# Delta-rule sample states fetched during the scans, update products over 32-row groups, decays on ScalarE, stores per group, and a shorter gate block

**Profile.** One profiled execution on the slowest core, in us unless ns is written; L12 is line 12 of the kernel. 1 busy time (PEld: TensorE's weight loads), 2 busy tenths in 40 slices (PEclk: granted clock), 3 DMA queues, 4 the chain that ended last, 5 costly groups with the idle time before them and its releaser, 6 DMA issues. The chain is left out here.

```text
span 3037.6 us, 50132 instructions
## 1 busy us (share of the span) xinstructions
PE 2850.9 (94%) x20343; PEld 2650.0 (87%) x20343; DVE 2338.1 (77%) x3051; ACT 1151.9 (38%) x1700; POOL 663.3 (22%) x452
## 2 busy tenths in 40 slices
PE   7989999999975888779998999999999999999998
PEld 6948889999864778548888999999999999999998
DVE  6149997996745675478867889898898888888887
ACT  4231222224743111434235555555555333333332
POOL 4553344683620432433320000000000000000000
PEclk9999999999997999789999999999999999999999
DMA  5543334687953000465435566666668865555543
GB/s 192 146 135 99 96 105 142 195 284 231 316 175 132 1 1 1 135 164 154 136 104 157 164 186 195 188 201 189 192 193 269 279 207 197 192 175 201 181 161 108
DMA packets 503491, 499.72 MB, mean 165 GB/s; under 512 B 33898, under 2 KB 439050, under 8 KB 501365
## 3 DMA queue, kind: packets, MB, share of 16 engines
q1 hardware_dynamic: 464400, 423.53, 45.6%
q0 software_dynamic: 12928, 42.02, 3.9%
q10 hardware_dynamic: 25936, 30.98, 2.9%
HBM read 381.13 MB, written 116.52 MB: 164 GB/s over the span
## 5 line engine op out<-in xcount | busy, mean ns | idle before, releaser
L3753 PE MATMUL om_ps<-om_hc,om_ring 128*128 128x272 f32 x5376 | 681.1, 290 | 9.2 <-issue 7.7
L3753 PEld LDWEIGHTS om_ps<-om_hc,om_ring 128*128 128x128 f32 x5376 | 680.0, 189 | 10.4 <-issue 7.8
L3770 PE MATMUL om_ps<-om_hc,om_ring 128*128 128x272 f32 x5376 | 680.7, 290 | 3.5 <-DVE om_ring L3802 2.7
L3770 PEld LDWEIGHTS om_ps<-om_hc,om_ring 128*128 128x128 f32 x5376 | 679.7, 189 | 4.4 <-DVE om_ring L3802 3.3
L4003 ACT ACTIVATE om_ring<-om_late 128x1024 fp32r<-128x1024 f32 x301 | 318.7, 1059 | 384.7 <-PE om_ps L3770 263.8
L3802 DVE TENSOR_TENSOR om_ring<-om_late,om_ring 128x1024 fp32r<-128x1024 f32 x301 | 366.0, 1220 | 72.1 <-ACT om_ring L4003 71.8
L598 PEld LDWEIGHTS pm_ps<-h,w_ring 128*128 128x128 f32 x2688 | 350.6, 190 | 14.4 <-issue 13.5
L598 PE MATMUL pm_ps<-h,w_ring 128*128 128x280 f32 x2688 | 355.2, 294 | 5.1 <-issue 4.1
L538 POOL TENSOR_TENSOR w_ring<-w_raw,w_ring 128x1024 fp32r<-128x1024 f32 (+2 forms) x102 | 232.7, 2302 | 284.0 <-ACT w_ring L641 283.9
L4003 ACT ACTIVATE om_ring<-om_raw 128x1024 fp32r<-128x1024 f32 x155 | 164.1, 1059 | 203.0 <-PE om_ps L3770 133.7
L624 PE MATMUL pm_ps<-w_ring,h 128*128 128x512 f32 (+2 forms) x1152 | 236.5, 364 | 2.7 <-PEq L2765 2.7
(11 more groups left out here) (601 smaller groups left out, 3923.2 us busy)
## 6 DMA issues: line engine op xcount, KB each, us to landing
hid_scratch<-om_x SPq DMA_DIRECT2D x64, 952.0 KB, 7.4
om_hc<-hid_scratch SPq DMA_DIRECT2D x56, 1088.0 KB, 11.4
w_raw<-in_w_in SPq DMA_DIRECT2D x112, 512.0 KB, 4.2
om_late<-in_w_up SPq DMA_DIRECT2D x85, 512.0 KB, 4.9
om_late<-in_w_down SPq DMA_DIRECT2D x85, 512.0 KB, 5.3
om_raw<-in_w_up SPq DMA_DIRECT2D x43, 512.0 KB, 5.1
om_raw<-in_w_down SPq DMA_DIRECT2D x43, 512.0 KB, 5.2
ao_raw<-in_w_out SPq DMA_DIRECT2D x32, 384.0 KB, 3.9
```

The source lines that it names most:

```text
L3753: last = pe.matmul(ps[:, bank_of(q, idx), 0:HM], f32r(ring[:, n % SLOTS, a, P * k:P * (k + 1)]), f32r(hc[:, c, b, k, :]), start=(idx in (0 ...
L3770: last = pe.matmul(ps[:, bank_of(q, idx) + i, 0:HM], w, f32r(hc[:, slot, b, GJ * half + j, :]), start=(idx in (0, 1, 3) and j == a == b == 0),
```

**Starting point.**

| What | us |
|---|---|
| median of three runs (lowest, highest) | 3047.25 (3041.87, 3054.38) |
| span of the profiled execution, its own time from the first to the last instruction | 3037.6 |
| `scans` | 986 to 1226.8 |
| `scans_tail` | 1226.8 to 1325.9, 99.1 |
| `gate_and_norm` | 1325.9 to 1347.2, 21.3 |

**Computes.**

```python
# ssd_chunk_scan
S_new = Sf * jnp.exp(cum[:, -1])[:, :, None, None] + jnp.einsum('bshn,bshp->bhpn', bc * w_end, xdt)
...
# gdn_chunk_scan
rhs = vc * bc[..., None] - jnp.einsum('bhik,bhkv->bhiv', kc * (bc * jnp.exp(cum))[..., None], Sf)
u = lax.linalg.triangular_solve(lower, rhs, left_side=True, lower=True, unit_diagonal=True)
...
S_new = Sf * jnp.exp(last)[..., None] + jnp.einsum('bhjk,bhjv->bhkv', kc * jnp.exp(last - cum)[..., None], u)
```

**Modification.** In words:

- The eight fetches of delta-rule states move from the head of the tail to the end of SP's list in `scans`. They go into tiles 0 and 1 of `tm`, which both scans have left after their second item; six waits in front of them see to that. The turned SSD states (`s_smp`) and the tail's `z` go to tiles 2 and 3 instead.
- `b_own` and `u_own` hold four samples instead of eight. Rows 0 to 31 hold the tokens of samples 0 to 3 and rows 32 to 47 those of samples 4 to 7, picked by `member4`. An update product takes one group of 32 rows, so even products use rows 0 to 31 and odd ones rows 32 to 63. `u_own` has a buffer for each head.
- The decay is a ScalarE Copy with a scale for each 128 x 128 state, in place, ahead of the sum: 48 for the SSD states, in two parts, and 48 for the delta rule. VectorE adds four products at a time. Four banks of PSUM are used in turn.
- The transposes of `sT` wait for the end of the SSD loop. States are stored per pair of heads (SSD) and per head (delta rule) as the loops go on.
- The tail's Silu (ScalarE) and its product with the norm (GpSimd) move from `gate_and_norm` to the end of `scans_tail`. In `gate_and_norm` VectorE makes the low parts of the weights, last in its list, and ScalarE makes their high parts later. GpSimd has no work there.

```diff
 def scans:  @block.sync
             sp.dma_start(level[1][:, :], consts["c_level_tail"]).then_inc(p["level_in"], 16)
+            sp.wait_ge(p["turned"], 2 * HC)
+            sp.wait_ge(s["x_ready"], 4)
+            sp.wait_ge(s["skip_ready"], 2)
+            sp.wait_ge(s["s_done"], 2)
+            sp.wait_ge(d["wk_ready"], 2)
+            sp.wait_ge(d["r_ready"], 2)
+            for b in range(DB):
+                sp.dma_start(sample_states(sb)[:, b], dram["state_gdn"][0, b].rearrange("h k v -> k h v")
+                             ).then_inc(p["samples_in"], 16)
...
 def scans_tail:  @block.sync
-            for b in range(DB):
-                sp.dma_start(st_smp[:, b], dram["state_gdn"][0, b].rearrange("h k v -> k h v")).then_inc(d["loaded"], 16)
...
+            for q in range(6):
+                sp.wait_ge(s["upd_out"], 2 * q + 2)
+                sp.dma_start(dram["ssm_sample"][0, :, 2 * q:2 * q + 2].rearrange("b r p n -> (r p) b n"), s_nat[:, :, q, :]
+                             ).then_inc(saved, 16)
...
-            sp.wait_ge(s["upd_out"], 12)
-            for b in range(DB):
-                sp.dma_start(nat(dram["ssm_sample"][0, b]), s_nat[:, b]).then_inc(saved, 16)
+            for h in range(HC):
+                sp.wait_ge(d["upd_out"], 2 * h + 2)
+                sp.dma_start(dram["gdn_sample"][0, :, h].rearrange("b k v -> k b v"), st_smp[:, :, h, :]).then_inc(saved, 16)
...
  @block.tensor, ssd
-                    if x >= 2:
-                        pe.wait_ge(s["upd_out"], x - 1)
-                    pe.matmul(e_ps[x % 2][:, :, :], xdtw[:, P * q:P * (q + 1)], b_own[:, q // 3, 4 * half:4 * half + 4, :],
+                    rows = rows_of_half(half)
+                    if x == 2:
+                        pe.wait_ge(s["s_ready"], 1)
+                    if x >= 4:
+                        pe.wait_ge(s["upd_out"], x - 3)
+                    pe.matmul(e_ps[x % 4][:, :, :], xdtw[rows, P * q:P * (q + 1)], b_own[rows, q // 3, :, :],
                               start=True, stop=True).then_inc(s["upd"], 1)
-                pe.wait_ge(s["s_ready"], 1)
+                pe.wait_ge(s["upd_out"], 12)
...
  @block.scalar, ssd
+                act.wait_ge(s["turned"], 24)
+                act.wait_ge(s["el_ready"], 2)
+                for q in range(6):
+                    for b in range(DB):
+                        act.activation(s_nat[:, b, q, :], s_nat[:, b, q, :], ACT.Copy, scale=el_nat[:, q, b:b + 1]
+                                       ).then_inc(s["decayed"], 1)
+                    if q == 2:
+                        yield
                 act.wait_ge(s["sT_turned"], 1)
...
  @block.scalar, delta
+                act.wait_ge(kq_used, HC)
+                for h in range(HC):
+                    for b in range(DB):
+                        act.activation(st_smp[:, b, h, :], st_smp[:, b, h, :], ACT.Copy, scale=sb["el"][:, 5 + b, 12 + h:13 + h]
+                                       ).then_inc(d["decayed"], 1)
+                act.wait_ge(tg["z_tail"], 32)
+                act.activation(z_tail[:, 0:2 * DBm], z_tail[:, 0:2 * DBm], ACT.Silu).then_inc(tg["silu"], 1)
...
  @block.vector, delta (ssd alike)
+                    now = st_smp[:, 4 * half:4 * half + 4, h, :]
                     dve.wait_ge(d["upd"], x + 1)
-                    for j in range(4):
-                        b = 4 * half + j
-                        now = st_smp[:, b, h, :]
-                        last = dve.scalar_tensor_tensor(out=now, in0=now, scalar=sb["el"][:, 5 + b, 12 + h:13 + h],
-                                                        in1=a_ps[x % 2][:, j, :], op0=ALU.mult, op1=ALU.add)
-                    last.then_inc(d["upd_out"], 1)
+                    dve.wait_ge(d["decayed"], 4 * (x + 1))
+                    dve.tensor_tensor(now, now, (*a_ps, *c_ps)[x % 4][:, :, :], ALU.add).then_inc(d["upd_out"], 1)
```

More of the change, by code:

```diff
@@ L1694, in delta @@
             def delta():
-                pe.wait_ge(d["loaded"], 128)
                 for h in range(HC):
@@ L1727, in delta @@
                     h, half = divmod(x, 2)
+                    rows = rows_of_half(half)
                     pe.wait_ge(d["own_ready"], h + 1)
-                    if x >= 2:
-                        pe.wait_ge(d["upd_out"], x - 1)
-                    pe.matmul(a_ps[x % 2][:, :, :], wk[:, h, :], u_own[:, h % 2, 4 * half:4 * half + 4, :],
+                    if x == 2:
+                        pe.wait_ge(d["st_ready"], 1)
+                    if x >= 4:
+                        pe.wait_ge(d["upd_out"], x - 3)
+                    pe.matmul((*a_ps, *c_ps)[x % 4][:, :, :], wk[rows, h, :], u_own[rows, h, :, :],
                               start=True, stop=True).then_inc(d["upd"], 1)
@@ L1798, in ssd @@
             def ssd():
+                for half in range(2):
+                    rows = slice(32 * half, min(TAIL, 32 * (half + 1)))
+                    dve.tensor_copy(member4[rows, :], sb["members"][rows, 1 + 4 * half:5 + 4 * half]).then_inc(s["member4"], 1)
                 dve.wait_ge(s["rows_done"], 1)
@@ L1807, in ssd @@
                 dve.wait_ge(zeroed, 1)
+                dve.wait_ge(s["member4"], 2)
                 for k in range(2):
-                    for b in range(DB):
-                        last = dve.tensor_scalar(b_own[0:n, k, b, :], tm[0:TAIL, 4, T_B + P * k:T_B + P * (k + 1)],
-                                                 sb["members"][0:TAIL, b + 1:b + 2], None, ALU.mult)
+                    last = dve.tensor_tensor(b_own[0:n, k], bc(tm[0:TAIL, 4, T_B + P * k:T_B + P * (k + 1)].unsqueeze(1), [n, 4, NB]),
+                                             bc(member4[0:n, :].unsqueeze(2), [n, 4, NB]), ALU.mult)
                 last.then_inc(s["own_ready"], 1)
@@ L1944, in _ @@
                              ).then_inc(sb["ao_raw_in"][q], 16)
[L1945 to L1948 removed]
+            sp.wait_ge(sb["states_saved"], 16 * (6 + HC + 2))
         @block.scalar
         def _(act):
[L1952 to L1955 removed]
             act.wait_ge(s["gated"], 1)
@@ L1970, in _ @@
                                    ).then_inc(s["out"], 1)
+                if i == 0:
+                    for q in range(PARTS):
+                        act.wait_ge(sb["ao_raw_in"][q], 16)
+                        act.activation(w_half(0, q).bitcast(F32R), sb["ao_raw"][:, q, :], ACT.Copy).then_inc(sb["ao_hi_ready"][q], 1)
                 if i == 1:
@@ L1999, in _ @@
             step(dve.reciprocal(ss[0:n, 4, :], ss[0:n, 4, :]))
-            dve.wait_ge(s["norm_c_done"], 1)
             scale_tile(dve, step, sb, 4, n, z_tail[:, DBm:2 * DBm]).then_inc(s["normed"], 1)
+            for q in range(PARTS):
+                dve.wait_ge(sb["ao_hi_ready"][q], 1)
+                dve.tensor_tensor(w_half(1, q).bitcast(F32R), sb["ao_raw"][:, q, :], w_half(0, q), ALU.subtract
+                                  ).then_inc(sb["ao_split"][q], 1)
         @block.tensor
```

75 lines of the change are left out of this document (30 added, 45 removed).

**Forecast.** In tail and gate block the chain that ends last was taken to bound the kernel; -9.7 - 6.1 + 0.0 - 6.2 = -22.0 makes the span 3015.6 and, with the runs' median 9.65 above it, 3025 us (range 3014 to 3038).

**Effect.** Faster: a run takes 0.5% less time than it did.

| | before | after |
|---|---|---|
| median of runs (lowest, highest) | 3051.79 (3041.87, 3055.45), 6 runs | 3033.79 (3017.14, 3036.57), 6 runs |
| ratio after/before | | 0.995, 95% interval 0.993 to 0.997 |
| span of the profiled execution | 3037.6 | 3015.1 |
| tail (`scans_tail`) | 99.1 | 86.6 |
| gate block (`gate_and_norm`) | 21.3 | 14.8 |

The kernel became 0.5% faster, some 15 us (9 to 21); the two medians lie 18.0 us apart. The profiled execution after took 3017.14 us and was the shortest of its six, so the difference of the two spans (22.5 us) is no measure of the change. Ahead of the tail 2.4 us are missing, behind the gate block 1.1, in work that the diff doesn't touch. The two blocks lost 12.5 and 6.5 us, together 19.0, which lies within the interval.

A forecast was written before the change was run, and what follows sets the result against it.

The forecast's parts named there:

- Front: Tail up to the first update product: moving the eight state fetches into the scans saves 9.7 us (8.4 to 11.7).
- SSD loop: Tail's SSD state updates: twelve VectorE additions some 0.61 us apart take 10.1 us for 16.2, so -6.1.
- with half a microsecond for more products at the low clock: SSD loop: allowance that brings the summed 9.6 us to 10.1.
- The pair as one: SSD loop: two products on different 32-row groups overlap and take the time of one, 0.89 us at full clock.
- Rival 2: Row groups don't overlap; only the SSD loop feels it, +2.6 us, total 3028; chance 0.12.
- Rival 4: Update products run cold, one by one; at 2.2 us a product the kernel takes 3054; chance 0.05.
- The decays' 0.29: Both loops: one ScalarE decay of 128 columns was taken to cost 0.29 us.
- The drain that was named without a price: SSD loop: changing TensorE's tiling mode drains the array, paid once at each end of a one-mode loop.
- Delta loop: Last SSD addition to next block: 21.8 us before and after, set by ScalarE's decays and Silu, so 0.0.
- The first product starts 5.2 us behind S: Delta loop: its first update product starts 5.2 us after the last SSD addition (S), for 3.6 before.
- end ahead of the decays: Delta loop: VectorE's 10.1 us and TensorE's 0.89 a product finish before ScalarE's decays.
- Gate block: `gate_and_norm`: VectorE's first product takes 0.95 us for 6.10, block some 15.1 us, so -6.2 (-4 to -7).

The follow-up runs named there:

- fetch_back: Changed kernel with the eight delta-rule state fetches back at the head of SP's list in the tail; tail 95.9 us for 86.6.
- rows_only: Kernel before with nothing but its update products cut to one group of 32 rows; tail 115.8 us for 99.1.
- four_groups: `reorder` with odd heads' update products on rows 64 to 127, so four row groups; tail 85.0 us, ratio to the kernel before 0.9936.
- reorder: Changed kernel, no work added: products with `u` first, delta loop directly behind SSD loop, Silu before delta decays, `s_out` last; tail 84.4 us for 86.6, ratio 0.9928.
- gate_back: Changed kernel with Silu, norm product and both weight parts back where they were before; gate block 19.1 us for 14.8, tail 86.9.
- after_again: The changed kernel itself, timed again beside `four_groups`; 3033.37 us for 3045.71, ratio 0.9949, tail 87.5.
- late_stores: `four_groups` with the last three delta-rule state stores moved behind the gate block's weight fetches; tail 80.4 us, gate block 14.7, ratio 0.9908.

**Why the prediction was right or wrong.**

- **Front, -9.7:** measured -9.5. The delta-rule step took 14.0 us (one slow head, five fast ones) for 14.1, from 5.7 us behind the block's start for 5.9. The SSD states landed 20.5 us behind it, 1.6 later than worked out from the rate, which cost a wait of 0.72: the states released the transposes, where the prediction had the end of the step decide. `fetch_back` gives the 9.3 back.
- **SSD loop, -6.1:** measured -4.3. The step that failed is "with half a microsecond for more products at the low clock". The pair as one was right, and so was the start, but the clock stayed at 0.50 for the whole loop; a pair takes 1.71 and not under 1.22, and TensorE, not VectorE, sets the pace. Rival 2 comes to nearly the same time, -3.5, by the wrong cause: `rows_only` and `four_groups` show the passes side by side. Rival 4 had the clock right, but not one by one. The decays' 0.29 (0.30 by the prediction's own sum, 0.296 measured) and their hiding place were right. The drain that was named without a price is some 0.13 us a change (`reorder`).
- **Delta loop, 0.0:** measured +1.3, by the same clock: transposes of `sT` 1.54 for 0.85 (0.7 more), then decays 14.1 for 13.9 and 1.93 for 1.35 from GpSimd's product to the next block. That the term came out this near is in part luck. "The first product starts 5.2 us behind S" failed: 8.3, as the products with `u` ran at the low clock too. And the products did not "end ahead of the decays": the last decay ended at 1304.37, VectorE's last addition at 1308.07, and the additions waited 0.42 us a pair for TensorE instead of standing 1.16 apart behind ScalarE. What ended the block was still Silu with GpSimd's product (1309.04), but by only 1 us over VectorE and 0.6 over SP's last store (1308.48), and `gate_back` shows that without Silu and product the block would hardly be shorter. The wait that ended this loop could have been ordered away (`reorder`).
- **Gate block, -6.2:** measured -6.5, by the steps given. `gate_back` gives back 4.3 of it; the rest is the longer first operation of before, 6.10 us where `gate_back` has 2.59.
- **Sum, -22.0:** measured -19.0. The span of 3015.6 that was worked out and the 3015.1 of the profile agree by chance: 3 us too much in the loops, 3.5 us of drift outside the blocks. The median of 3033.8 lies in the range and 8.8 above the forecast. Of that, 4.5 us come from the kernel before itself, with a median of 3051.79 over six runs for the 3047.25 over three that the forecast started from, and 3 us are terms; for the rest, executions differ in their scans by more than that (`after_again`'s profile has 260.8 us of scans and a span of 3029.9). What remains between the stages' 0.62% and the measured 0.5% is within the interval.
- **The rivals:** none happened as written. Faster by over 0.5% had 0.79; the time measured stands on that bound.

**What to carry to other kernels.**

Work out small products at both of TensorE's clock levels, for each row group alone, and see which engine paces the loop at either; give products that run side by side twice as many PSUM banks as there are products in step. When work moves to an idle engine, follow what stands behind it in that engine's list: here the decays were cheap and their place behind a late transpose was not. And look at SP's queue once the engines are done, for it can hold a block as well as any of them.

**What the runs showed of the hardware.**

- Products over two groups of 32 rows ran for 30 us almost without a pause at a granted clock of 0.50 in the changed kernel, and the clock was at 0.50 in the loops of all seven profiles that have such products. Over 128 rows the clock was back at 1.00 within 3 to 6 us of the SSD loop's first product in all five. With four groups it rose 11 us into the loops in one profile (`four_groups`) and not at all in the other (`late_stores`). What in the rows sets the clock stays open.
- A product of VectorE with two operands in SBUF (48 x 288, one of two that otherwise take 0.81 together) lasted 1.71 us beside a GpSimd product on only 16 partitions.
- In one stretch of the scans (from 1019 to 1025) TensorE's clock was at 1.00 in one execution of the kernel before and at 0.53 in another, with nothing changed; their scans differ by 14.9 us.
- A change of the row groups that TensorE's passes use held the next pass back by some 0.13 us at the lower clock (0.35 from start to start for 0.21).
